# Squares of two state tiles moved from ACT to GpSimd, with a new order on every queue

## The chip, the cores and the metric

The kernel runs as one program on the 8 cores of a Trainium2 chip. Each core has five engines with an instruction queue of their own: TensorE (PE, matmuls; PEld is its weight load), VectorE (DVE), ScalarE (ACT), GpSimd (POOL) and SyncE (SP, which only issues DMAs here). The time is the device time of the slowest core, in microseconds (us), as the median of several runs.

## The reference, cut to what matters

One layer of a hybrid encoder: an RMSNorm, a combined input projection of 2560 columns, two mixers (a gated convolution of width 3, and an RG-LRU: a convolution of width 4, two block-diagonal gates and a linear recurrence), an output projection, a second RMSNorm, a squared-ReLU MLP of 4096 hidden columns and a final RMSNorm.

```python
hn = rms_norm(x, norm1_g)
g_b, g_c, x_a, x_l, g_l = split(hn @ w_in)            # 5 x 512 columns
out_a = g_b * conv3(g_c * x_a)
c_l = conv4(x_l) + b
r, i = sigmoid(c_l @ wa + ba), sigmoid(c_l @ wx + bx)
a = exp(-8 * r * softplus(a_param))
h_t = a_t * h_{t-1} + sqrt(1 - a^2) * i * c_l         # over 4096 frames of a stream
out_b = h * gelu(g_l)
x = x + concat([out_a, out_b]) @ w_out
x = x + relu(rms_norm(x, norm2_g) @ w_up)^2 @ w_down
y = rms_norm(x, norm_f_g)
```

There are 4 prompt streams of 4096 frames and 32 short streams of 64 frames, with a model width of 1024.

## The kernel before, in words

A core owns half a prompt stream (2048 rows) and four short streams (256 rows). The recurrence needs the state at the start of the half. Every core therefore also computes the recurrent branch alone for the first half of its stream, in four **state tiles** L0 to L3 of 512 rows, and a flag decides whether that state is used. Then come the **main tiles** M0 to M3 of 512 rows, which go through the whole layer, and the tile S with the short streams. The mixing order is L0, S, L1, L2, L3, M0, M1, M2, M3. The MLP of S runs among the mixing of L2, L3 and M0; the MLP of a main tile runs among the mixing of the next one.

State tiles arrive transposed, 128 channels by 512 rows, 8 blocks each, in two halves u=0, 1 of two 128x1024 slots. The function `hL` (DVE, line 1626) scales the blocks into `sb_hT`. The slots are then squared in place: `sqL` (ACT, L1007) does it, four operations of 128x1024 f32 a tile. `add` (POOL, L2534) adds the two slots of a half, `ss` (PE, L387) sums over the channels with a matmul by ones, and `rstd_ln`, `rstd_exp` (ACT, L1015, L1021) make the norm factor, by which `xb` (DVE) multiplies the projection. So no `xb` of a state tile can run before its squares, its two adds and its two `ss` are done. `x_load(t, u)` of a state tile is a DMA on ACT's queue; it waits for an earlier `ss`, since the slots are reused.

Names that the steps use. PE: `xl, gl, xa, gc, gb` are the projections (L404), `conv` the width-4 convolution as four f32 matmuls with diagonals (L448), `gate` (L455), `tp1, tp2` the transposes (L461), `out` (L487), `up` (L499), `down` (L522), `down_last` (L536). DVE: `tap` and `ya` (L1630) are convolution taps, `xcb` (L1755) a cast, `ig`, `b`, `scan` (L1784, L1778), `pb`, `mixa`, `mixb`, `res`, `sq`. ACT: `xc0` (L1055), `th` (L1065), `aa` (L1083), `a2` (L1089), `mult` (L1099), `ta` (L1104), `gelu` (L1078), `relu` (L1117), and `functions(...)`, a table load (L1025) before functions of another set. POOL: `head`, `tail`, `state_x`, `state_h`, `h0`, `pbh`, `pbt` and `fix0` copy a few columns, `sq` squares odd chunks of the MLP (all of them for S), and POOL also issues DMAs: `cast_in` (the 20 columns blocks of w_in, cast to bf16 on the way), `cast_wout`, `cast_ring` (the MLP weights, chunk by chunk, into a ring of slots) and `store`. SP issues `in_back` and `ring_back`, which write the cast weights to a scratch tensor `wscr`, and `ring_load` and `proj_load`, which read them back for later tiles. For the MLP of S the ring has four slots: `cast_ring(n)` for n from 4 on waits until `up(S, n-4)` is done and `ring_back(n-4)` has landed.

The order on each of the five queues is written out by hand at the end of each engine's function, call by call; there is no scheduler at run time. Each call waits on semaphores for its inputs, and what stands behind a waiting call on its queue waits too.

Of the kernel before, what the change touches and what calls it, by code (L numbers as in the profile page):

```python
# [66 lines left out]

CONV_PE = [(t, c) for t in LS for c in range(2)]
# [49 lines left out]
def build_program(plan=None):  # L118
# [19 lines left out]
    with ExitStack() as es:  # L138
# [72 lines left out]
        p_set, p_add, p_head, p_tail, p_h0, p_pbh, p_pbt, p_sox, p_soh, p_sq, p_fix = (sem("p_" + n) for n in ("set", "add", "head", "tail", "h0", "pbh", "pbt", "sox", "soh", "sq", "fix"))  # L211
# [157 lines left out]
        def tensor_program(eng):  # L369
# [185 lines left out]
            gate(L0, 1, 1, 5)
            xl(S, 0, 7)
            xl(S, 1, 2)
            xa(S, 0, 7)
            gate(L0, 2, 0, 6)
            gate(L0, 2, 1, 7)  # L560
            gc(S, 0, 2)
            gate(L0, 3, 0, 5)
            gl(S, 0, 4)
            gate(L0, 3, 1, 7)
            gate(S, 0, 0, 6)
            gate(S, 0, 1, 5)
            gate(S, 1, 0, 6)
            gate(S, 1, 1, 5)
            ss(L1, 0, 3)
            xl(S, 2, 5)  # L570
            gb(S, 0, 6)
            ss(L1, 1, 3)
            xa(S, 1, 7)
            gc(S, 1, 2)
            gl(S, 1, 6)
            xl(S, 3, 4)
            xl(L1, 0, 5)
            xl(L1, 1, 7)
            gb(S, 1, 6)
            xl(L1, 2, 4)  # L580
            for n in range(0, 2):
                ss(L2, n, 3)
            gate(S, 2, 0, 5)
            conv(L1, 0, 2)
            gate(S, 2, 1, 7)
            xl(L1, 3, 4)
            gate(S, 3, 0, 5)
            gate(S, 3, 1, 6)
            gate(L1, 0, 0, 7)
            gate(L1, 0, 1, 2)  # L590
            conv(L1, 1, 5)
            xa(S, 2, 6)
            halo("gc", 5)
            gate(L1, 1, 0, 2)
            gate(L1, 1, 1, 4)
            ss(L3, 0, 3)
            halo("xa", 2)
# [11 lines left out]
            ss(L3, 1, 3)  # L609
            xl(L2, 0, 6)  # L610
            xl(L2, 1, 4)
            out(S, 0, 6)
            conv(L2, 0, 4)
            out(S, 1, 6)
            tp2(S, 0, 4)
            xl(L2, 2, 3)
            xl(L2, 3, 5)
            gate(L2, 0, 0, 7)
            conv(L2, 1, 6)
            tp2(S, 1, 2)  # L620
            gate(L2, 0, 1, 4)
            xl(L3, 0, 5)
            xl(L3, 1, 4)
            gate(L2, 1, 0, 7)
            up(S, 0)
            tp1(M0, 0, 2)
            gate(L2, 1, 1, 7)
            up(S, 1)
            gate(L2, 2, 0, 6)
            gate(L2, 2, 1, 7)  # L630
# [3 lines left out]
            gate(L2, 3, 1, 7)  # L634
            conv(L3, 0, 6)
            tp1(M0, 1, 4)
            for n in range(4, 6):
                up(S, n)
            conv(L3, 1, 6)
            for n in range(6, 8):  # L640
                up(S, n)
            gate(L3, 0, 0, 7)
            gate(L3, 0, 1, 2)
            xl(L3, 2, 4)
            tp1(M0, 2, 7)
            xl(L3, 3, 2)
            gate(L3, 1, 0, 6)
            gate(L3, 1, 1, 5)
            up(S, 8)
            tp1(M0, 3, 2)  # L650
            for n in range(9, 11):
                up(S, n)
            xl(M0, 0, 6)
            xl(M0, 1, 7)
            xa(M0, 0, 5)
            for n in range(11, 13):
                up(S, n)
            gc(M0, 0, 6)
            gate(L3, 2, 0, 4)
            gate(L3, 2, 1, 2)  # L660
            gl(M0, 0, 7)
            up(S, 13)
            gate(L3, 3, 0, 5)
            gate(L3, 3, 1, 2)
            up(S, 14)
            gate(M0, 0, 0, 4)
            gate(M0, 0, 1, 5)
            up(S, 15)
            xl(M0, 2, 6)
            gate(M0, 1, 0, 5)  # L670
            gate(M0, 1, 1, 2)
            gb(M0, 0, 4)
            xa(M0, 1, 6)
            up(S, 16)
            gc(M0, 1, 5)
            up(S, 17)
            gl(M0, 1, 2)
            xl(M0, 3, 4)
            for n in range(18, 20):
                up(S, n)  # L680
            gate(M0, 2, 0, 6)
            up(S, 20)
            gate(M0, 2, 1, 4)
            gb(M0, 1, 3)
            xa(M0, 2, 4)
            gc(M0, 2, 6)
            up(S, 21)
            gate(M0, 3, 0, 7)
            gate(M0, 3, 1, 2)
            up(S, 22)  # L690
            gl(M0, 2, 5)
            up(S, 23)
            gb(M0, 2, 4)
            xa(M0, 3, 6)
            gc(M0, 3, 2)
            up(S, 24)
            gl(M0, 3, 6)
            gb(M0, 3, 4)
            for n in range(25, 27):
                up(S, n)  # L700
            out(M0, 0, 6)
            up(S, 27)
            out(M0, 1, 6)
            tp2(M0, 0, 2)
# [33 lines left out]
            gl(M1, 0, 7)
            xl(M1, 2, 6)
            for n in range(7, 10):  # L740
                down(M0, 0, n)
            gb(M1, 0, 7)
            down(M0, 0, 10)
            gate(M1, 2, 0, 6)
            gate(M1, 2, 1, 7)
            down(M0, 0, 11)
# [5 lines left out]
            down_last(M0, 0, 2)  # L752
            xl(M1, 3, 6)
            down_last(M0, 0, 3)
            gb(M1, 1, 6)
            for n in range(4, 6):
                down_last(M0, 0, n)
            xa(M1, 2, 4)
            gate(M1, 3, 0, 7)
            gc(M1, 2, 6)  # L760
            down(M0, 1, 0)
            gate(M1, 3, 1, 7)
            down(M0, 1, 1)
            gl(M1, 2, 6)
            gb(M1, 2, 7)
            for n in range(2, 4):
                down(M0, 1, n)
            xa(M1, 3, 6)
            for n in range(4, 6):
                down(M0, 1, n)  # L770
            gc(M1, 3, 7)
            gl(M1, 3, 6)
            down(M0, 1, 6)
            gb(M1, 3, 6)
# [12 lines left out]
            for n in range(1, 5):  # L787
                down_last(M0, 1, n)
            tp2(M1, 2, 6)
            down_last(M0, 1, 5)  # L790
            tp2(M1, 3, 4)
            for n in range(0, 15):
                up(M1, n)
            tp1(M2, 0, 7)
            for n in range(15, 18):
                up(M1, n)
            tp1(M2, 1, 7)
            up(M1, 18)
# [20 lines left out]
            gate(M2, 1, 1, 7)  # L819
            for n in range(1, 3):  # L820
                down(M1, 0, n)
            gc(M2, 0, 6)
            gl(M2, 0, 7)
            xl(M2, 2, 6)
            for n in range(3, 5):
                down(M1, 0, n)
            gb(M2, 0, 6)
            xa(M2, 1, 7)
            down(M1, 0, 5)
            gate(M2, 2, 0, 6)  # L830
            gate(M2, 2, 1, 7)
            down(M1, 0, 6)
# [3 lines left out]
            for n in range(7, 9):  # L836
                down(M1, 0, n)
            gb(M2, 1, 6)
            xa(M2, 2, 7)
            gate(M2, 3, 0, 6)  # L840
            down(M1, 0, 9)
            gate(M2, 3, 1, 6)
# [6 lines left out]
            gl(M2, 3, 7)  # L849
            gb(M2, 3, 6)  # L850
            down(M1, 0, 11)
            for n in range(0, 2):
                down_last(M1, 0, n)
            out(M2, 0, 6)
            down_last(M1, 0, 2)
            out(M2, 1, 6)
            down_last(M1, 0, 3)
            tp2(M2, 0, 5)
            out(M2, 2, 6)
            down(M1, 1, 0)  # L860
            tp2(M2, 1, 5)
            out(M2, 3, 6)
            for n in range(1, 3):
                down(M1, 1, n)
            tp2(M2, 2, 6)
            for n in range(3, 11):
                down(M1, 1, n)
            tp2(M2, 3, 5)
            down(M1, 1, 11)
            for n in range(0, 4):  # L870
                down_last(M1, 1, n)
            for n in range(0, 10):
                up(M2, n)
            tp1(M3, 2, 5)
            for n in range(10, 13):
                up(M2, n)
            tp1(M3, 3, 4)
            for n in range(13, 15):
                up(M2, n)
            xl(M3, 0, 4)  # L880
            xl(M3, 1, 5)
            xa(M3, 0, 7)
            for n in range(15, 19):
                up(M2, n)
# [2336 lines left out]
```

## Time and profile before

| | before |
|---|---|
| median of 3 runs | 906.1 us (903.92 to 906.14) |
| profiled execution | 905.6 us |
| its span, slowest core (core 0) | 904.1 us |
| spans of the 8 cores | 894.8 to 904.1 us |
| busy on core 0: PE, DVE, ACT, POOL | 839.1, 462.7, 408.1, 221.0 us |
| table loads on ACT | 54, 1.283 us each |

The span is from the first to the last instruction of one core; the profiled execution's own time is 1.5 us more. Busy times are averages over stages with different limits: PE is busy for 93% of the span, but the stretch up to about 245 us, in which the state tiles, S and M0 are mixed, has other limits than what follows.

### The profile page before, as it was taken

What the parts mean: (1) busy time and instruction counts of PE and PEld (TensorE: products, weight loads), DVE (VectorE), ACT (ScalarE), POOL (GpSimd) and SP (SyncE); (2) the same over time, 40 slices, a digit from 0 to 9 for tenths busy, and PEclk for the clock granted to TensorE, in tenths of its full rate; (3) what the DMA queues carried; (4) which work ended last, traced back from release to release, by engine and by line L of the source; (5) the groups of instructions that cost most, each with busy time, mean ns of one, the idle gap of its engine ahead of it and who ended that gap; (6) DMA issues with size and microseconds to landing.
All of it is one profiled execution on the core that took longest, in us unless ns stands there. A gap on an engine that the chain in (4) does not pass through costs nothing.

```text
span 904.1 us, 14264 instructions; the slowest of 8 cores (894.8 to 904.1 us)
## 1 busy us (share of the span) xinstructions
PE 839.1 (93%) x4168; PEld 399.8 (44%) x4168; DVE 462.7 (51%) x725; ACT 408.1 (45%) x667; POOL 221.0 (24%) x379
## 2 busy tenths in 40 slices
PE   2868799989899999999799999999999999999997
PEld 1433545545544444444344444444444444444443
DVE  4698788999723315531724555735436742321014
ACT  4675898787433315411435556213463520333011
POOL 6143313665224312111032202002233200033100
PEclk9988999999999999999999999999999999999999
DMA  9994577987677697788395453436465324564542
GB/s 208 211 215 125 119 251 151 195 150 149 154 197 186 134 218 171 160 200 186 103 317 186 164 187 120 158 105 211 155 182 153 110 79 140 166 208 152 170 132 93
DMA packets 74090, 150.76 MB, mean 167 GB/s; under 512 B 8608, under 2 KB 8736, under 8 KB 73248
## 3 DMA queue, kind: packets, MB, share of 16 engines
q1 hardware_dynamic: 54576, 99.18, 35.5%
q0 software_dynamic: 14832, 31.73, 21.1%
q10 hardware_dynamic: 4608, 18.96, 6.7%
q8 instruction: 36, 0.59, 0.3%
q14 instruction: 38, 0.31, 0.1%
HBM read 142.69 MB, written 31.52 MB: 193 GB/s over the span
## 4 chain that ended last, share of the span: by engine, by line
PE 78%; DMA 8%; DVE 6%; issue 5%; ACT 1%; POOL 1%; DVEq 0%; ACTq 0%; SPq 0%; POOLq 0%
PE ps L499 25%; PE ps L522 19%; PE ps L404 14%; PE ps L536 7%; PE ps L487 7%; DMA sb_ring<-wscr 3%; PE ps L448 2%; DMA sb_ring<-wall 2%; PE ps L387 2%; DMA wscr<-sb_ring 1%; DMA sb_xsl<-xl 1%; DVE sb_t_xc L1630 1%; PE ps L461 1%; PE ps L455 1%; DVE sb_t_i L1784 1%
## 5 line engine op out<-in xcount | busy, mean ns | idle before, releaser
L499 PE MATMUL ps<-sb_hT,sb_ring 128*128 128x512 bf16 (+1 forms) x896 | 175.6, 352 | 4.8 <-DMA sb_ring<-wscr 2.4
L1117 ACT ACTIVATE sb_rl<-ps 128x512 bf16<-128x512 f32 (+1 forms) x160 | 86.2, 553 | 134.5 <-PE ps L499 113.4
L404 PE MATMUL ps<-sb_hT,sb_ring 128*128 128x512 bf16 (+1 forms) x512 | 118.2, 382 | 10.1 <-DVE sb_t_xb L1735 3.8
L499 PEld LDWEIGHTS ps<-sb_hT,sb_ring 128*128 128x128 bf16 x896 | 87.2, 98 | 89.1 <-issue 11.1
L522 PE MATMUL ps<-sb_ring,sb_uT 128*128 128x512 bf16 x464 | 110.7, 379 | 1.4 <-ACT sb_rl L1117 1.1
L1028 ACT ACTIVATE sb_junk<-sb_xsl 128x1024 bf16<-128x1024 f32 x46 | 48.4, 1052 | 133.5 <-DVE sb_xsl L1622 129.2
L2625 POOL TENSOR_TENSOR sb_uT<-sb_rl 128x512 bf16<-128x512 bf16 x64 | 69.6, 1089 | 148.1 <-ACT sb_rl L1117 139.2
L1622 DVE TENSOR_TENSOR sb_xsl<-ps,sb_xsl 128x512 f32<-128x512 f32 (+1 forms) x48 | 41.2, 866 | 114.8 <-PE ps L536 86.5
L1622 DVE TENSOR_TENSOR sb_uT<-sb_rl 128x512 bf16<-128x512 bf16 x64 | 30.6, 485 | 110.3 <-ACT sb_rl L1117 99.0
L499 PE MATMUL ps<-sb_hT,sb_uS 128*128 128x512 bf16 x384 | 85.3, 379 | 0.0
L404 PEld LDWEIGHTS ps<-sb_hT,sb_ring 128*128 128x128 bf16 x512 | 50.5, 100 | 72.9 <-issue 21.4
L1025 ACT ACT_TABLE_LOAD x54 | 69.3, 1283 | 4.7 <-issue 3.6
L522 PEld LDWEIGHTS ps<-sb_ring,sb_uT 128*128 128x128 bf16 x464 | 45.2, 98 | 56.1 <-issue 2.0
L487 PE MATMUL ps<-sb_wout,sb_mix 128*128 128x512 bf16 x288 | 65.4, 379 | 2.4 <-DVE sb_xsl L1622 1.7
L1630 DVE SCALAR_TENSOR_TENSOR sb_t_xc<-sb_t_xb,sb_par,sb_t_xc 128x512 f32<-128x512 f32 (+1 forms) x84 | 63.1, 773 | 7.9 <-ACT sb_t_xc L1055 5.9
L522 PE MATMUL ps<-sb_uS,sb_uT 128*128 128x512 bf16 x272 | 61.1, 379 | 1.3 <-DVE sb_xsl L1622 1.1
L2528 POOL DMA_DIRECT2D sb_ring<-wall x64 | 36.1, 564 | 102.9 <-DMA wscr<-sb_ring 44.9
L499 PEld LDWEIGHTS ps<-sb_hT,sb_uS 128*128 128x128 bf16 x384 | 37.4, 98 | 44.6
L1622 DVE TENSOR_TENSOR sb_hT<-ps,sb_par 128x1024 bf16<-128x1024 bf16 x36 | 43.3, 1218 | 18.7 <-PE ps L461 17.1
L404 PE MATMUL ps<-sb_hT,sb_uT 128*128 128x256 bf16 (+1 forms) x256 | 47.4, 336 | 2.9 <-DVE sb_t_xb L1735 1.2
L487 PEld LDWEIGHTS ps<-sb_wout,sb_mix 128*128 128x128 bf16 x288 | 27.6, 98 | 36.5 <-issue 5.8
L2633 POOL DMA_DIRECT2D yp<-sb_xsl x10 | 5.6, 560 | 153.5 <-DVE sb_xsl L1630 153.5
(121 smaller groups left out, 1040.0 us busy)
## 6 DMA issues: line engine op xcount, KB each, us to landing
sb_ring<-wscr SPq DMA_DIRECT2D x168, 256.0 KB, 3.4
sb_uS<-wscr SPq DMA_DIRECT2D x116, 256.0 KB, 3.3
sb_ring<-wall POOLq DMA_DIRECT2D x68, 256.0 KB, 6.3
wscr<-sb_ring SPq DMA_DIRECT2D x68, 256.0 KB, 4.8
sb_xsl<-xp ACTq DMA_DIRECT2D x16, 512.0 KB, 5.8
sb_xsl<-xl ACTq DMA_DIRECT2D x6, 1024.0 KB, 10.9
yp<-sb_xsl POOLq DMA_DIRECT2D x10, 512.0 KB, 4.9
sb_uT<-wall POOLq DMA_DIRECT2D x16, 256.0 KB, 25.2
```

Source lines behind the costliest of these rows:

```text
L404: ins = mm(out=bank_ap(b, N), lhsT=w[:, kc * 128:(kc + 1) * 128], rhs=h_ap(t, False, kc, col0, N), start=(kc == 0), stop=(kc == 7))
L487: ins = mm(out=bank_ap(b), lhsT=mix[:, kc * 512 + j * 128:kc * 512 + (j + 1) * 128], rhs=wout[:, kc * 1024 + half * 512:kc * 1024 + (half ...
L499: ins = mm(out=bank_ap(b, t.N), lhsT=w[:, kc * 128:(kc + 1) * 128], rhs=h_ap(t, True, kc, 0, t.N), start=(kc == 0), stop=(kc == 7))
L522: ins = mm(out=bank_ap(b), lhsT=u_ap(q, 2 * kp + i, j * 128, 128), rhs=w[:, i * 512:(i + 1) * 512], start=(kp == 0 and i == 0), stop=False)
L536: ins = mm(out=bank_ap(b), lhsT=u_ap(q, 2 * kp + i, j * 128, 128), rhs=w[:, i * 512:(i + 1) * 512], start=False, stop=(kp == 15 and i == 1))
L1025: eng.preload_act_table_set(name)
L1028: eng.activation(out=junk[:], in_=x, func=AF.Square, accum_out=ss_).then_inc(done, 1)
L1117: eng.activation(out=rl[:, (k % 3) * 512:(k % 3) * 512 + t.N], in_=bank_ap(state["bank"]["up", t, fc], t.N), func=AF.Relu).then_inc(a_relu, 1)
L1622: return eng.tensor_tensor(out=out, in0=in0, in1=in1, op=op)
L1630: return eng.scalar_tensor_tensor(out=out, in0=in0, scalar=s, in1=in1, op0=op0, op1=op1)
L2528: eng.dma_start(out=ring_ap(n), in_=wall[CH_UP + (k if what == "up" else 32 + k), :, 0:1024]).then_inc(l_cast[ring_slot(n)], 16)
L2625: eng.tensor_tensor(out=u_ap(t, fc, 0, t.N), in0=r_, in1=r_, op=ALU.mult).then_inc(p_sq, 1)
```

## The change

1. The squares of L2 and L3 (the third and fourth state tile), eight operations of 128x1024 f32, are taken off ACT and done by POOL, with a new function `sqP` and a new semaphore. `add` of these tiles waits for it. L0 and L1 stay on ACT.
2. All five orders are rewritten. PE, DVE and SP issue the same operations as before in another order (267, 487 and 290 of 548, 629 and 380 calls stand at another place, by at most 10, 34 and 64 places). Some banks of PE's results change with it.
3. ACT issues the same operations but for the eight squares and the table loads: 54 before, 60 after (three more of the exp set, three more of the gelu set, one more of the log set, one fewer of the sqrt set).

```diff
+SQ_POOL = (L2, L3)
...
+            def sqP(t, u, i):
+
+                k = L_SLOT[t][u] + i
+                pool.wait_ge(v_hL, 8 * LS.index(t) + 4 * u + 2 * i + 2)
+                eng.tensor_tensor(out=xap(k), in0=xap(k), in1=xap(k), op=ALU.mult).then_inc(p_sqL, 1)
+
             def add(t, u):
 
                 k = L_SLOT[t][u]
-                pool.wait_ge(a_sqL, 4 * LS.index(t) + 2 * u + 2)
+                if t in SQ_POOL:
+                    pool.wait_ge(p_sqL, 4 * SQ_POOL.index(t) + 2 * u + 2)
+                else:
+                    pool.wait_ge(a_sqL, 4 * LS.index(t) + 2 * u + 2)
```

The stretches of the new orders that the prediction speaks of, as the calls follow each other:

```text
POOL before: head(S,0) cast_in 0-3 load_wbd cast_in 4-10 head(S,1) add(L0,0) add(L0,1) cast_in 11-16 ...
POOL after:  head(S,0) .. cast_in 0-3 load_wbd add(L0,0) add(L0,1) cast_in 4-6 tail(L0,0..1) head(S,1) cast_in 7-9
             tail(L0,2..3) cast_in 10-11 fix0(0) state_x(S,0) cast_in 12-14 fix0(1) state_x(S,1) add(L1,0) cast_in 15
             sqP(L2,0,0) sqP(L2,0,1) pbt(S,0) cast_in 16 fix0(2..3) add(L1,1) add(L2,0) h0(L0,0) cast_in 17-18 h0(L0,1)
             head(S,2..3) h0(L0,2) sqP(L2,1,0) sqP(L2,1,1) add(L2,1) h0(L0,3) cast_in 19 head(L1,0) pbh(S,1) cast_wout 0-3 ...
             cast_ring 0-1 head(L1,2..3) sqP(L3,0,0) tail(L1,0..2) state_x(S,2) sqP(L3,0,1) cast_ring 2 add(L3,0) pbh(S,2)
             tail(L1,3) state_x(S,3) cast_ring 3 sqP(L3,1,0) pbh(S,3) sqP(L3,1,1) pbt(S,2..3) add(L3,1) state_h(S,2) ...
ACT before:  .. th(S,0,1) sqL(L1,1,0) th(S,1,0) sqL(L1,1,1) th(S,1,1) x_load(L2,1) aa(S,0..1) [sqrt] mult(L0,0..1) ..
ACT after:   .. th(S,1,1) aa(S,1) [sqrt] mult(L0,0..1) a2(L0,2..3) x_load(L2,1) sqL(L1,1,0..1) a2(S,0) .. mult(S,0) a2(S,1)
             [log] rstd_ln(L1) [gelu] gelu(S,0..1) xc0(S,2) [sqrt] mult(S,1) xc0(S,3) x_load(L3,0..1) [exp] rstd_exp(L1)
             [log] rstd_ln(L2) [exp] th(S,2,0) ...
DVE before:  derive_a diagonals(0) derive_b derive_c hL(L0,0,0) hL(L0,0,1) hL(L0,1,0) hL(L0,1,1) diagonals(1) ..
DVE after:   derive_a derive_b derive_c hL(L0,0,0) hL(L0,0,1) diagonals(0..1) hL(L0,1,0) hL(L0,1,1) ..
SP before:   ring_back 0-1 store_state(S) in_back 12-13 ring_back 2-3 in_back 14,15,16,8,4,0,17,9,5,1,18,10,6
             ring_back 4-9 in_back 2 ring_back 10-31 in_back 19 ring_load 32-45 in_back 11,7,3 ring_load 46 ..
SP after:    ring_back 0 in_back 12-16 store_state(S) in_back 8,4,0 ring_back 1-5 in_back 17 ring_back 6-7 in_back 9
             ring_back 8-18 in_back 5,1 ring_back 19-26 in_back 18 ring_back 27-28 in_back 10,6 ring_back 29-30
             ring_load 32 ring_back 31 ring_load 33-42 in_back 2,19,11,7 ring_load 43-44 in_back 3 ring_load 45 ..
PE before:   .. up(M1,14) tp1(M2,0) up(M1,15) ..       after: .. up(M1,16) tp1(M2,0) up(M1,17) ..
SP before:   proj_load 20,21 ring_back 95 proj_load 22 ring_load 96 ..   after: proj_load 20 ring_back 93-95 ring_load 96-121 proj_load 21 ..
```

## Rows read from the trace of the kernel before

**Rows 1.** The view by core: span, mean granted clock of TensorE

```profile
core 0: 904.1 us, clock 0.986
```

**Rows 2.** Busy time by stretch, core 0 (header line names the columns)

```profile
core 0: us, PE busy (x) PEld busy (x) DVE busy (x) ACT busy (x) POOL busy (x), PEclk, DMA share, GB/s
...
55.00:103.00 48.00, 36.72 (x204) 19.16 (x202) 40.92 (x71) 33.93 (x53) 22.36 (x35) 0.91 0.68 160
103.00:145.00 42.00, 41.00 (x217) 22.12 (x218) 34.65 (x65) 35.94 (x61) 5.09 (x18) 0.96 0.61 177
145.00:245.00 100.00, 91.01 (x534) 49.74 (x533) 91.20 (x127) 73.91 (x124) 52.25 (x89) 1.00 0.81 163
500.00:905.00 405.00, 394.84 (x1896) 180.86 (x1894) 162.60 (x247) 139.18 (x230) 60.23 (x89) 1.00 0.47 149
```

**Rows 3.** The chain of waits, 0 to 160 us: start, length, what

```profile
46.10 2.88 issue
...
57.33 11.63 DMA sb_xsl<-xl
...
146.60 5.96 DMA wscr<-sb_ring
```

**Rows 4.** Timeline, POOL's adds and what DVE ran: start, length, instruction [idle before]

```profile
45.94 3.12 DVE L1755 CAST sb_t_i<-sb_t_xc 128x512 bf16<-128x512 f32 x1
46.37 2.36 POOL L2534 TENSOR_TENSOR sb_xsl<-sb_xsl 128x1024 f32<-128x1024 f32 x1
...
72.25 4.69 POOL L2534 TENSOR_TENSOR sb_xsl<-sb_xsl 128x1024 f32<-128x1024 f32 x2
72.75 2.00 DVE L1626 TENSOR_SCALAR sb_a_tA<-sb_a_pb,sb_par 128x256 f32<-128x256 f32 x1 [0.17 <-DVE sb_a_pb L1622]
74.86 2.36 DVE L1630 SCALAR_TENSOR_TENSOR sb_a_tA<-sb_a_pb,sb_par,sb_a_tA 128x256 f32<-128x256 f32 x1
```

**Rows 5.** Timeline of DVE, the same shapes with POOL idle

```profile
103.69 0.43 DVE L1755 CAST sb_t_i<-sb_t_xc 128x512 bf16<-128x512 f32 x1
...
105.56 0.35 DVE L1626 TENSOR_SCALAR sb_a_tA<-sb_a_pb,sb_par 128x256 f32<-128x256 f32 x1 [0.18 <-DVE sb_a_pb L1622]
106.03 0.48 DVE L1630 SCALAR_TENSOR_TENSOR sb_a_tA<-sb_a_pb,sb_par,sb_a_tA 128x256 f32<-128x256 f32 x1
```

**Rows 6.** The squares on ACT, 50 to 110 us: shapes, count, busy, mean ns

```profile
L1007 ACT ACTIVATE sb_xsl<-sb_xsl 128x1024 f32<-128x1024 f32 x10 | 10.4, 1059 | 0.2 <-DVE sb_hT L1626 0.2
```

**Rows 7.** Timeline of ACT around a table load

```profile
58.88 1.28 ACT L1025 ACT_TABLE_LOAD   x1
60.17 1.34 ACT L1099 ACTIVATE sb_t_i<-sb_t_i,sb_small 128x512 f32<-128x512 f32 x2
```

**Rows 8.** Timeline of DVE, 55 to 120 us: two of its waits

```profile
69.06 1.67 DVE L1626 TENSOR_SCALAR sb_hT<-sb_xsl,sb_par 128x512 bf16<-128x512 f32 x4 [2.60 <-DMA sb_xsl<-xl]
...
111.10 0.42 DVE L1622 TENSOR_TENSOR sb_a_pb<-ps,sb_a_tA 128x256 f32<-128x256 f32 x1 [2.30 <-PE ps L404]
```

**Rows 9.** Timeline of PE: waits that matter, in brackets

```profile
67.03 6.01 PE L404 MATMUL ps<-sb_hT,sb_ring 128*128 128x256 bf16 x24 [3.30 <-ACT sb_t_xb L1078]
...
77.71 3.21 PE L404 MATMUL ps<-sb_hT,sb_ring 128*128 128x512 bf16 x8 [3.79 <-DVE sb_t_xb L1735]
...
103.07 0.59 PE L455 MATMUL ps<-sb_t_i,sb_wbd 128*128 128x512 bf16 x2 [3.15 <-DVE sb_t_i L1755]
...
173.57 1.03 PE L499 MATMUL ps<-sb_hT,sb_ring 128*128 128x256 bf16 x8 [0.56 <-DMA sb_ring<-wall]
...
450.67 13.08 PE L499 MATMUL ps<-sb_hT,sb_ring 128*128 128x512 bf16 x48 [2.41 <-DMA sb_ring<-wscr]
...
480.72 0.61 PE L461 MATMUL ps<-sb_identb,sb_hb 128*128 128x128 bf16 x8 [1.44 <-DVE sb_hb L1626]
```

**Rows 10.** Timeline of POOL at the start

```profile
9.79 3.86 POOL L2516 DMA_DIRECT2D sb_uT<-wall  x7
...
13.75 2.39 POOL L2534 TENSOR_TENSOR sb_xsl<-sb_xsl 128x1024 f32<-128x1024 f32 x1
```

More of the change, by code:

```diff
@@ L643, in tensor_program @@
[L643 to L649, printed above, removed]
+            xl(L3, 3, 5)
+            gate(L3, 1, 0, 7)
+            gate(L3, 1, 1, 6)
             tp1(M0, 3, 2)
-            for n in range(9, 11):
+            for n in range(8, 10):
                 up(S, n)
[L653 to L656, printed above, removed]
+            xl(M0, 0, 5)
@@ L1144, in scalar_program @@
             derive_a()
-            x_load(S, 0)
             derive_b()
-            x_load(S, 1)
+            for n in range(0, 2):
+                x_load(S, n)
+            x_load(L1, 0)
             for n in range(0, 2):
@@ L1198, in scalar_program @@
                 a2(L0, n)
+            x_load(L2, 1)
             for n in range(0, 2):
-                a2(S, n)
-            for n in range(2, 4):
-                mult(L0, n)
+                sqL(L1, 1, n)
+            a2(S, 0)
+            mult(L0, 2)
+            ta(S, 1)
+            mult(L0, 3)
             mult(S, 0)
-            x_load(L3, 0)
-            mult(S, 1)
+            a2(S, 1)
+            functions("natural_log_exp_and_others")
+            rstd_ln(L1)
             functions("gelu_apprx_tanh_and_others")
@@ L1895, in vector_program @@
             for n in range(0, 2):
+                diagonals(n)
+            for n in range(0, 2):
                 hL(L0, 1, n)
-            diagonals(1)
             scale1(S, 0)
@@ new lines, in vector_program @@
+            ya(M0, 0, 0)
+            xcb(M0, 1)
+            b(L3, 1)
+            for n in range(2, 4):
+                ig(L3, n)
+            scan(L3, 0)
+            for n in range(1, 3):
+                ya(M0, 0, n)
+            xb(M0, 2)
+            mixa(M0, 0)
+            ig(M0, 0)
+            scan(L3, 1)
+            b(L3, 2)
+            scan(L3, 2)
+            b(L3, 3)
+            ig(M0, 1)
+            tap(M0, 2, 1)
+            fix(0)
+            pb(M0, 1)
+            for n in range(2, 4):
+                tap(M0, 2, n)
@@ new lines, in vector_program @@
+            ya(M1, 0, 0)
+            tap(M1, 2, 2)
+            sq(M0, 30)
+            ig(M1, 0)
+            tap(M1, 2, 3)
+            xcb(M1, 2)
+            for n in range(1, 3):
+                ya(M1, 0, n)
+            mixa(M1, 0)
+            ig(M1, 1)
+            pb(M1, 1)
+            epi(M0, 0, 0)
+            xb(M1, 3)
+            epi(M0, 1, 0)
+            ig(M1, 2)
+            for n in range(1, 4):
+                tap(M1, 3, n)
+            for n in range(2, 4):
+                epi(M0, n, 0)
@@ L2460, in vector_program @@
             sq(M3, 8)
+            for n in range(0, 3):
+                y(M2, n)
             sq(M3, 10)
@@ L2678, in pool_program @@
             for n in range(0, 2):
[L2679 removed]
+                sqP(L2, 1, n)
+            add(L2, 1)
+            h0(L0, 3)
+            cast_in(19)
             head(L1, 0)
[L2681 to L2682 removed]
+            pbh(S, 1)
+            for n in range(0, 4):
+                cast_wout(n)
+            pbt(S, 1)
             head(L1, 1)
[L2684 to L2688 removed]
+            for n in range(0, 2):
+                state_h(S, n)
@@ L2696, in pool_program @@
+            state_x(S, 3)
+            cast_ring(3)
+            sqP(L3, 1, 0)
+            pbh(S, 3)
+            sqP(L3, 1, 1)
+            for n in range(2, 4):
+                pbt(S, n)
+            add(L3, 1)
+            state_h(S, 2)
+            head(L2, 0)
+            state_h(S, 3)
+            for n in range(0, 2):
+                h0(L1, n)
+            head(L2, 1)
+            h0(L1, 2)
+            tail(L2, 0)
             for n in range(2, 4):
-                tail(L1, n)
+                head(L2, n)
@@ L2731, in pool_program @@
-            sq(S, 4)
-            cast_ring(11)
-            sq(S, 5)
+            head(L3, 1)
+            sq(S, 1)
+            pbh(M0, 0)
+            for n in range(7, 9):
+                cast_ring(n)
+            for n in range(2, 5):
+                sq(S, n)
+            h0(L2, 0)
+            head(L3, 2)
+            tail(L3, 0)
+            cast_ring(9)
+            sq(S, 5)
+            h0(L2, 1)
+            for n in range(10, 12):
+                cast_ring(n)
+            tail(L3, 1)
@@ L2776, in pool_program @@
-            for n in range(18, 20):
+            head(M0, 2)
+            pbt(M0, 1)
+            cast_ring(21)
+            tail(M0, 2)
+            h0(L3, 1)
+            head(M0, 3)
+            for n in range(17, 19):
                 sq(S, n)
+            tail(M0, 3)
+            cast_ring(22)
             for n in range(2, 4):
                 h0(L3, n)
+            pbh(M0, 2)
+            sq(S, 19)
+            pbt(M0, 2)
+            for n in range(23, 27):
+                cast_ring(n)
@@ L2878, in pool_program @@
             sq(M1, 17)
+            pbh(M2, 0)
             sq(M1, 19)
-            for n in range(0, 2):
-                tail(M2, n)
-            h0(M1, 3)
             sq(M1, 21)
@@ L2964, in pool_program @@
             sq(M3, 31)
-            store(M2, 3)
+            for n in range(2, 4):
+                store(M2, n)
+            pbt(M3, 3)
         def sync_program(eng):
@@ L3093, in sync_program @@
+            for n in range(93, 96):
+                ring_back(n)
+            for n in range(96, 122):
+                ring_load(n)
+            proj_load(21)
+            ring_load(122)
+            for n in range(22, 25):
                 proj_load(n)
-            ring_back(95)
-            proj_load(22)
-            for n in range(96, 120):
+            for n in range(123, 129):
                 ring_load(n)
-            proj_load(23)
-            for n in range(120, 122):
+            for n in range(25, 27):
+                proj_load(n)
```

1885 lines of the change are left out of this document (913 added, 972 removed).

## Prediction

> **What bounds the kernel now.** I read the view by core first: core 0 is the slowest, at a clock of 0.986, so its trace is the one to argue from [rows 1]. The view by stretches comes next. From 500 us on PE is busy for 394.84 of 405.00 us, so nothing but PE's own gaps can be won there. In 145 to 245 us both PE (91.01 of 100) and DVE (91.20) are nearly full, and in 103 to 145 us PE is (41.00 of 42). Only in 55 to 103 us is there room: PE 36.72, DVE 40.92 and ACT 33.93 of 48.00 us [rows 2]. The change puts its eight squares into 55 to 115 us. The chain of waits then says what the chain hangs on there. Three of its pieces there are called "issue" and are over 2 us long; the longest, 2.88 us, stands in the rows [rows 3]. The timeline shows what they are. While POOL runs an `add` (2.36 us), DVE stands in one instruction: a cast takes 3.12 us where the same shape takes 0.43 with POOL idle, a TENSOR_SCALAR 2.00 for 0.35, a tap 2.36 for 0.48 [rows 4, 5]. So a POOL operation of 128x1024 f32 is a stop of DVE, and three such stops lie on the chain already.
>
> **The sum, part by part.** It is made against the profiled execution, 905.6 us, which lies 0.5 us under the median of 906.1.
>
> *Eight squares on POOL.* The kernel has none of 128x1024 on POOL; the nearest row is the add of the same size, 2.36 us (4.69 for two) [rows 4]. A square reads one tensor twice, so I take the same 2.36. The three freezes shown cost DVE 3.12-0.43 = 2.69, 2.00-0.35 = 1.65 and 2.36-0.48 = 1.88 us, 2.07 in the mean. Eight make 16.6 us. From above the bound is 8 x 2.69 = 21.5 us, from below 0, if each square met an idle DVE.
>
> The Trainium skill, in SBUF — State Buffer, "Who interferes with whom", says that a GpSimd operation and a DVE one contend for a shared port pair only where DVE works in a 2-port mode or reads two SBUF operands; one with a single SBUF input outside these modes passes. By that rule `xb` and `pb`, which read PSUM, would run beside a square, and the sum of freezes would be some 2 us smaller. The three frozen shapes of this case [rows 4] agree with the rule. No row used here shows an exempt one.
>
> What covers these 16.6 us? DVE's waits in 55 to 118 us: 2.60 us for the load of the second half of L2 and 2.30 us for PE before `pb(S,3)` [rows 8], and three shorter ones of 0.9 to 1.8 us, which I do not count fully: say 2 of their 3.8. That makes 6.9. Further, PE waits 3.15 us before `gate(L1,2,0)` for a cast that stood behind the add of L3's second half at 99.7 us [rows 9]. In the new order that add comes only after `pb(S,3)`, so this hole closes, but the squares of L3 come in its place. I give back 3 us. The rest, 16.6 - 6.9 - 3 = 6.7 us, would be late at `out(S,0)` (118 us in the trace of before); the new order of DVE takes `xb(S,2)` and `xb(S,3)` ahead of S's second gated channel, so PE's two waits of 3.30 and 3.79 us there close in part [rows 9], worth perhaps 2 us. I take +4.7. After 103 us PE has 1.0 of 42 us free, so the delay isn't made good. From both sides: -4 (the waits close and the freezes hide) to +15.
>
> *ACT.* Eight squares at 1.059 us go, 8.5 us in all [rows 6]. Six more table loads come, 6 x 1.28 = 7.7 us [rows 7]. ACT has 14 of 48 us free in 55 to 103 us [rows 2]. So ACT gains nothing, and I take 0. One place could cost: four loads now stand among `gelu(S,1)` and `th(S,2,0)`, two of them between `rstd_ln(L1)` and `rstd_exp(L1)`, 2.6 us plus two gelus, on which `xb(L1,0)` waits. `xb(L1,0)` is behind the freezes on DVE anyway; without this cover it would be late by up to 3 us. Bounds -2 to +3.
>
> The Trainium skill, in ScalarE: Activation LUTs, "What ACT_TABLE_LOAD costs", gives a load about 1.28 us and a drain of about 1.38 us besides. By that the six loads would cost 16 us instead of 7.7. In this trace the load runs from 58.88 to 60.16 and the next activation begins at 60.17, and I go by that [rows 7].
>
> `x_load(L2,1)` moves behind the sqrt load, two `mult` and two `a2`, which wait for `ig` behind two squares. It would be issued some 2 to 3 us later than at 57.33. Its landing took 11.63 us and is on the chain [rows 3]; what DVE does meanwhile is delayed by the same freezes, so this is inside the +4.7. The casts of w_in are moved later, to about 60 to 80 us for the last, so this load shares the DMA with fewer. I put nothing on that.
>
> *Start.* DVE builds the diagonals after the first four `hL`, not before, which brings the first squares forward by 0.4 us at most. POOL does both adds of L0 before `cast_in` 4 to 10, seven issues of 3.86 us ahead of the add at 13.75 us [rows 10]. The add can start when its squares end, near 12.9 us, 0.8 us earlier. I take -1.0; bounds 0 (the weights of the first projection land no earlier) and -3 (the DMA is freer without the seven casts). The casts 4 to 6 are wanted by 43 us and now issued near 20, which their landing allows only narrowly: +2 at worst.
>
> *SP's queue.* Seven `in_back` that ran before `ring_back(4)` now stand between ring backs 5 and 29. Each `cast_ring(n+4)` waits for the return of n, 5.96 us at 146.60 [rows 3], and PE waits for such casts already, 0.56 us once [rows 9]. The DMA is busy at 0.81 in this stretch [rows 2]. Less is in the queue when the ring starts, so the first returns are quicker, the later slower. I take +0.5; bounds -2 and +7.
>
> *From 245 us on.* `tp1(M2,0)` comes after two more `up` of 1.7 us, so PE's wait of 1.44 us for it goes. `proj_load` 21 and 22 leave the place ahead of `ring_load(96)`, for which PE waits 2.41 us [rows 9]; one issue less is about 0.4 us. Moved `y`, `fin`, `store` and `store_state(M3)` run beside PE or before the last half tile's store. I take -1.2; bounds -3 and +2.
>
> Sum: +4.7 + 0 - 1.0 + 0.5 - 1.2 = +3.0 us. On the median that is **909.1 us**; its own range is 904 to 915.
>
> **The rivals.**
> *The new order wins (faster).* The three holes of PE in 55 to 103 us, 3.30, 3.79 and 3.15 us, end in a wait for DVE or ACT work that the order controls [rows 9]. If squares fall where DVE waits, freezes cost 16.6 - 9 - 3 = 4.6 us and half of the three holes (5.1) closes, with -2 at the start and -2 in the tail: 906.1 - 4.5 = 901.6 us. Against it: POOL's queue takes the squares in pairs, at once when `hL` is done and DVE has its next scaling ready, so they rarely meet an idle DVE. Chance 0.30.
> *They cancel.* The L3 squares come where PE is nearly full (41.00 of 42) and DVE is not (34.65), so half of their freezes cost nothing: 906 us. Chance 0.22.
> *The ring loop becomes the bound (slower).* Place: `up(S,6)` to `up(S,31)`. A ring back behind an `in_back` lands 1 to 1.5 us later, because 256 KB at the 163 GB/s of this stretch take 1.6 us [rows 2]; with seven of them and four slots in a loop, PE stands about 7 us. It decides once a cast lands later than PE's 0.56 us of today allows. Time: 906.1 + 3.0 + 6 = 915 us. Chance 0.10.
> *Forecast.* Chance 0.38.
>
> Slower by over 0.3% (2.7 us; about what can be told from no change) has 0.48, within 0.22, faster 0.30. The range for 8 in 10 reaches into the faster case and over the ring case: 899 to 917 us.
>
> **What would show it.** Right: eight POOL TENSOR_TENSOR of about 2.36 us more under one new line; for each a DVE instruction of 2 to 3 us beside it; DVE's busy time in 0 to 245 us up by over 10 us with equal counts; `out(S,0)` begins later than 118.3 us by 3 to 5; the chain has more "issue" pieces; 60 table loads at 1.28. Wrong: DVE shapes at their usual length beside the squares; the first `up` of M0 no later than 251.6 us, which would say that the order has paid for the freezes; PE waits for `sb_ring<-wall` of several us, which would be the ring rival; or a later start of `xa(S,0)` because its weights land late.

## The result: 909.7 us, slower than before by 0.5%

| | before | after |
|---|---|---|
| median | 905.4 us (903.9 to 906.1, 5 runs) | 909.7 us (908.2 to 911.6, 5 runs) |
| ratio to before | | 1.0051 (95%: 1.0035 to 1.0066) |
| profiled execution, its span | 905.6, 904.1 us | 909.6, 908.1 us |
| busy PE, DVE, ACT, POOL | 839.1, 462.7, 408.1, 221.0 us | 834.1, 477.0, 406.9, 240.5 us |
| first matmul of `out(S,0)`, median of 8 cores | 117.9 us | 127.6 us |

The forecast was 909.1 us in a range of 899 to 917. The total was met, but two of its terms were wrong by more than the sum, in opposite directions. The mark to follow through all runs is the first matmul of `out(S,0)`, which the prediction had put 3 to 5 us later. It is 9.7 us later. On the chip of the first four experiments cores 4 to 7 had a lower granted clock with every kernel (before took 914.5 us there), so for these four I read differences to before on that chip and the spans of cores 0 to 3.

The page of after, its first part:

```profile
PE 834.1 (92%) x4089; PEld 402.0 (44%) x4168; DVE 477.0 (53%) x725; ACT 406.9 (45%) x665; POOL 240.5 (26%) x387
```

The slowest core is core 6, at a granted clock of 0.980 (core 0 of before had 0.986 [rows 1]).

Busy time by stretch of core 6 of after, for [rows 2] (PE, PEld, DVE, ACT, POOL busy, then clock, DMA share, GB/s):

```profile
55.00:103.00 48.00, 34.94 (x139) 17.72 (x139) 46.05 (x62) 25.90 (x39) 36.09 (x47) 0.86 0.70 146
103.00:145.00 42.00, 35.72 (x215) 19.16 (x220) 35.45 (x60) 29.98 (x52) 12.01 (x18) 0.87 0.50 154
145.00:245.00 100.00, 91.17 (x536) 51.76 (x545) 92.76 (x131) 79.61 (x130) 51.95 (x87) 1.00 0.76 162
...
500.00:905.00 405.00, 396.15 (x1880) 182.61 (x1916) 167.82 (x252) 144.21 (x239) 56.93 (x90) 1.00 0.50 150
```

In 55 to 103 us DVE went from 40.92 to 46.05 of 48 us, while it finished fewer instructions (62 for 71). PE got 5 us less done in the next stretch, which [rows 2] had as nearly full. So the delay is there by 145 us. From 500 us on next to nothing has changed.

The timeline of core 6 of after shows the worst place. `hL(L3,...)` are four scalings of 128x512 on DVE, and PE waits for the last at `halo`, which projects L3's last two rows:

```profile
93.92 2.00 POOL L2548 TENSOR_TENSOR sb_xsl<-sb_xsl 128x1024 f32<-128x1024 f32 x1 [2.98 <-DVE sb_hT L1636]
...
96.58 1.89 POOL L2548 TENSOR_TENSOR sb_xsl<-sb_xsl 128x1024 f32<-128x1024 f32 x1
96.71 8.26 DVE L1636 TENSOR_SCALAR sb_hT<-sb_xsl,sb_par 128x512 bf16<-128x512 f32 x4
...
99.02 2.35 POOL L2557 TENSOR_TENSOR sb_xsl<-sb_xsl 128x1024 f32<-128x1024 f32 x1
...
102.78 1.91 POOL L2548 TENSOR_TENSOR sb_xsl<-sb_xsl 128x1024 f32<-128x1024 f32 x1
...
105.12 0.99 PE L437 MATMUL ps<-sb_hT,sb_uT 128*128 128x2 bf16 x32 [7.21 <-DVE sb_hT L1636]
```

A square, an add and a square follow each other on POOL, with small copies between them, and four instructions of DVE take 8.26 us; with POOL on tiny memsets (a run below) four of them take 2.34. PE stands 7.21 us. In and behind this hole the granted clock is at the lower of its two levels part of the time (1.2 instead of 2.4 GHz), as the fine windows of the same core say (column after the five engines):

```profile
90.00:100.00 10.00, 7.86 (x30) 3.57 (x29) 8.05 (x10) 6.46 (x12) 7.01 (x12) 1.00 1.03 154
100.00:110.00 10.00, 4.63 (x68) 3.19 (x70) 9.90 (x12) 3.28 (x6) 4.66 (x6) 0.51 1.05 247
110.00:120.00 10.00, 9.18 (x53) 5.45 (x52) 6.13 (x11) 6.91 (x13) 3.00 (x3) 0.81 0.35 132
```

### The profile page after: what moved, and what is told of

It reads as the page before. It is cut to its first block, busy times and chain, and to the rows that moved or that the text cites. A ratio compares the mean times of both kernels' runs of the same rounds, so it can differ in the third digit from the quotient of the medians.

```text
span 908.1 us, 14193 instructions; the slowest of 8 cores (900.8 to 908.1 us)
## 1 busy us (share of the span) xinstructions
PE 834.1 (92%) x4089; PEld 402.0 (44%) x4168; DVE 477.0 (53%) x725; ACT 406.9 (45%) x665; POOL 240.5 (26%) x387
## 4 chain that ended last, share of the span: by engine, by line
PE 74%; DVE 7%; issue 6%; DMA 5%; ACT 3%; POOL 2%; DVEq 0%; ACTq 0%; SPq 0%; POOLq 0%
PE ps L500 20%; PE ps L523 19%; PE ps L405 14%; PE ps L537 7%; PE ps L488 7%; PE ps L449 3%; PE ps L388 2%; DMA sb_xsl<-xp 2%; DMA ys<-sb_xsl 1%; PE ps L462 1%; PE ps L456 1%; DVE sb_xsl L1632 1%; DVE sb_t_xc L1640 1%; DVE sb_a_tA L1640 1%; DMA yp<-sb_xsl 1%
## 5 line engine op out<-in xcount | busy, mean ns | idle before, releaser
L500 PE MATMUL ps<-sb_hT,sb_ring 128*128 128x512 bf16 (+1 forms) x881 | 173.0, 349 | 5.5 <-DMA sb_ring<-wscr 2.5
L405 PE MATMUL ps<-sb_hT,sb_ring 128*128 128x512 bf16 (+1 forms) x497 | 113.8, 375 | 5.4 <-DVE sb_mix L1632 1.8
L1632 DVE TENSOR_TENSOR sb_uT<-sb_rl 128x512 bf16<-128x512 bf16 x64 | 33.9, 535 | 117.9 <-ACT sb_rl L1115 107.0
L1023 ACT ACT_TABLE_LOAD x60 | 77.0, 1283 | 10.4 <-PE ps L388 5.2
L1053 ACT ACTIVATE sb_t_xc<-sb_t_xb,sb_par 128x512 f32<-128x512 f32 (+1 forms) x28 | 21.2, 779 | 46.4 <-DVE sb_t_xb L1745 45.2
```

The costliest lines, as they stand in the source:

```text
L405: ins = mm(out=bank_ap(b, N), lhsT=w[:, kc * 128:(kc + 1) * 128], rhs=h_ap(t, False, kc, col0, N), start=(kc == 0), stop=(kc == 7))
L500: ins = mm(out=bank_ap(b, t.N), lhsT=w[:, kc * 128:(kc + 1) * 128], rhs=h_ap(t, True, kc, 0, t.N), start=(kc == 0), stop=(kc == 7))
L1023: eng.preload_act_table_set(name)
L1632: return eng.tensor_tensor(out=out, in0=in0, in1=in1, op=op)
```

## The experiments

All times are compared with the kernel before on the same chip. `out(S,0)` is the median over 8 cores of its first matmul, in one profiled execution of each kernel; the same kernel twice gave 127.6 and 128.1 us, and 115.6 and 115.1, so half a microsecond there means nothing. "c0-3" is the median span of cores 0 to 3 against before.

| run | `out(S,0)`, us | time against before |
|---|---|---|
| before | 117.9 | |
| after; again | 127.6; 128.1 | +4.3; +4.0 us (1.0048, 1.003 to 1.0066) |
| orders of after, squares on ACT | 115.6 | 908.9 for 914.5 (c0-3: -10.3) |
| the same, repeated | 115.1 | -9.0 (0.9899, 0.9878 to 0.992) |
| orders of before, squares on POOL | 130.9 | +13.8 (1.0145, 1.0118 to 1.0171; c0-3: +14.1) |
| early part of after, late of before | 128.3 | +12 (c0-3: +10.4) |
| early part of before, late of after | 118.6 | 1.001 (0.9992 to 1.0028; c0-3: -1.6) |
| only L2 on POOL | 123.7 | 0.999 (0.9977 to 1.0002) |
| only L3 on POOL | 118.8 | 0.9946 (0.9915 to 0.9977) |
| short squares on POOL | 109.4 | 890.5 and 892.2 for 906.2 |
| 20 memsets for a square (0.7 us) | 110.1 | 0.9849 (0.9826 to 0.9871) |
| 54 memsets for a square (2.0 us) | 112.3 | 0.9859 (0.9785 to 0.9933) |
| squares on ACT, one table load less | 115.0 | 0.9893 (0.9874 to 0.9911) |

### Squares or orders?

First run: the orders of after, squares on ACT.

```diff
-SQ_POOL = (L2, L3)
+SQ_POOL = ()
 (ACT)  sqL(L1, 1, 1)
+       sqL(L2, 0, 0); sqL(L2, 0, 1)
 ...    xc0(S, 2)
+       sqL(L2, 1, 0); sqL(L2, 1, 1)
 ...    th(L1, 0, 1)
+       sqL(L3, 0, 0); sqL(L3, 0, 1)
 ...    ta(S, 2)
+       sqL(L3, 1, 0)
 ...    th(L1, 1, 1)
+       sqL(L3, 1, 1)
 (POOL) all sqP taken out
```

> The kernel after with its orders on PE, DVE, SP and POOL, but the eight squares of L2 and L3 back on ACT (two behind sqL(L1,1,1), two behind xc0(S,2), two behind th(L1,0,1), one behind ta(S,2) and one behind th(L1,1,1)). Theory F (the squares on GpSimd stop DVE, and that is what out(S,0) is late by: 129.2 us after, 118.3 before): out(S,0) comes back to 118 to 122 us, DVE's busy time falls from 477 us to near 463, and the time is 901 to 903, since the late part of the new orders stays ahead (the last block of out(M0) is 8.1 us later after, the end only 4.0 us). Theory O (the new order of the first 130 us costs the time by itself, by late weights, table loads or DVE's order): out(S,0) stays at 126 us or later and the time is 908 to 911. Between them, both share: 904 to 907.

`out(S,0)` came at 115.6 us, even ahead of before and of what theory F had expected, and DVE's busy time fell to 458.9 us. Theory F holds, and the orders are no burden but a gain.

Second run: the orders of before, with `sqP(t,u,0)` and `sqP(t,u,1)` ahead of each `add(t,u)` of L2 and L3 on POOL and their `sqL` gone from ACT.

> The kernel before with its own orders, only the eight squares of L2 and L3 taken from ACT and done by POOL, each pair straight ahead of its add. Theory F: DVE's busy time goes up by 12 to 16 us, out(S,0) comes 6 to 10 us later than 118.3, and the time is 911 to 915, because nothing of the new orders gives it back. Theory O: the squares cost little by themselves (ACT gains 8.5 us and DVE waits anyway): 904 to 907.

It took 928.3 us, +13.8, and `out(S,0)` came at 130.9. So the eight squares cost 13 us in either order (130.9 - 117.9, and 128.1 - 115.1), net of what ACT is spared. That is more than theory F had expected (6 to 10); theory O falls.

### Early or late part?

Third and fourth run: on each queue one kernel's calls to a point near 250 us (PE at `up(M0,0)`, DVE at `res(M0,0)`), the other's from there.

> The kernel after up to the last block of out(M0) (near 250 us) on every queue, then the orders of before. Theory: the two parts add. The early part of after costs 8 us at that point, the late part of after gives 3 to 4 back; so here nothing is given back and the time is 912 to 914. Rival: what is given back is slack that any order after 250 us would find (PE ran into waits for DMA in 300 to 450 us that were there because it was early); then 909 to 910.

> The kernel before up to the last block of out(M0) (near 250 us) on every queue, squares on ACT, then the orders of after. If the parts add: 901 to 903, faster than both kernels. If what is given back is slack of the late start (the rival of the run before): 905 to 906.5, no change.

The third kernel was 10.4 us slower than before on cores 0 to 3, more than either expectation (6 to 8, or 3 to 4), and the fourth gained next to nothing, as its rival had said. To see why, I split the traces at the last matmul of `out(M0)`, the last of `out(M1)` and the first of `out(M2)` (median of cores 0 to 3 of each core's difference); ahead of the last two marks PE has the same calls behind it in both orders. From `out(M1)` to `out(M2)` the late orders of before take 142.7 us (before), 142.6 (second run) and 143.2 (third); those of after take 137.1 (after), 139.1 (fourth), 138.5 (first) and 137.8 (its repeat). So the late part is worth some 4.5 us in these. The fourth run still won nothing, because the stretch across the seam, `out(M0)` to `out(M1)`, took 186.0 us where both whole kernels take 183.5; the third run had the same loss, 185.7. By these marks the parts add, but a splice has a price of its own that neither theory had. Waits of PE between 430 and 600 us, before (core 1), then after (core 2), show where most of it lies:

```profile
PE ps L461 <- DVE sb_xsl L1622: 2.5, 1, 2.5
PE ps L461 <- DVE sb_hb L1626: 1.2, 1, 1.2
```

```profile
PE ps L462 <- DVE sb_hb L1636: 1.6, 1, 1.6
```

The 2.5 us behind `res` stand on all 8 cores of before and on none of after. With them goes a dip of the granted clock: 0.93 in 430 to 450 us on core 1 of before, 1.00 on core 2 of after. The wait for `sb_ring<-wscr` [rows 9] does not go: core 0 has 2.4 us of it before and 3.1 after. And the gain isn't the same everywhere. The wait for `sb_hb` is 3.5 to 4.4 us on cores 5 to 7 of after, and the stretch gives them at most 1.1 us; over all 8 cores its median goes from 142.1 to 138.5 us. In the fastest kernel below (short squares) it takes 142.5 us on cores 0 to 3, as in before, with waits of 2.1 to 4.7 us for `sb_hb` there.

### Which squares?

After once more, then with half of the squares on ACT at the places of the first run.

```diff
-SQ_POOL = (L2, L3)
+SQ_POOL = (L2,)        (sixth run)
+SQ_POOL = (L3,)        (seventh run)
```

> The kernel after, unchanged, beside the next three on one chip. Both theories: 3.5 to 6 us over the kernel before in the same rounds, out(S,0) 8 to 11 us later than in the kernel before.

> The kernel after with the four squares of L3 back on ACT and those of L2 on POOL. Theory E (each square costs alike: eight cost 12 to 13 us at out(S,0), so 1.6 us each): out(S,0) 5 to 7 us earlier than after, the time near that of before, -2 to +1 us. Theory P (what counts is the place: the squares of L3 hold DVE in hL(L3,1) while PE stands 7.21 us at halo for it, the squares of L2 meet covered time): out(S,0) 9 to 12 us earlier than after, the time 4 to 6 us under before, like with no squares on POOL.

> The kernel after with the four squares of L2 back on ACT and those of L3 on POOL. Theory E: as the run before, out(S,0) 5 to 7 us earlier than after, the time -2 to +1 us from before. Theory P: out(S,0) at most 3 us earlier than after, the time 2 to 5 us over before; PE's wait for sb_hT at halo stays at 6 us or more.

After came as expected (+4.0 us, `out(S,0)` 10.2 us later than before). Of the other two, neither theory is right as stated. Against 115.1 us with none on POOL, L2's four cost 8.6 us and L3's four 3.7; their sum, 12.3, is near the 13.0 of all eight. L3's are the cheap ones, although the wait of 7.2 us at `halo` is still there with L3 alone. DVE loses the same beside both: its busy time (median of 8 cores) is 460.3 us with no squares on POOL, 467.8 with L2's and 467.5 with L3's. What differs is which waits PE has there anyway. With no squares on POOL, and with L2's alone, PE waits for `ss` of L3 (first line, no squares on POOL, core 2); with L3's on POOL this wait is gone on all 8 cores, and so is one of 1.2 to 1.4 us for ACT at `gate`. So the hole of 7.2 us takes the place of 4.4 to 4.6 us and adds some 2.7 to the path. L2's squares open a hole where there was little: PE waits 1.7 us for a `pb` of S with no squares or L3's alone, and 4.9 us with L2's on seven of 8 cores (second line, only L2, core 2).

```profile
95.69 3.75 PE L388 MATMUL ps<-sb_xsl,sb_gfb 128*128 128x512 f32 x4 [3.23 <-POOL sb_xsl L2823]
```

```profile
82.70 1.87 PE L405 MATMUL ps<-sb_hT,sb_uT 128*128 128x256 bf16 x8 [4.86 <-DVE sb_a_pb L1870]
```

L2's squares fall in 55 to 80 us, where DVE is busy all the time in after (25.00 of 25.00 us on core 6). The times say the same less sharply: only L2 is 1.3 us under before (inside theory E), only L3 4.9 us under (outside both).

### What in a square costs the time?

```diff
             def sqP(t, u, i):
-                eng.tensor_tensor(out=xap(k), in0=xap(k), in1=xap(k), op=ALU.mult).then_inc(p_sqL, 1)
+                eng.tensor_tensor(out=xap(k)[:, 0:64], in0=xap(k)[:, 0:64], in1=xap(k)[:, 0:64], op=ALU.mult).then_inc(p_sqL, 1)
             def add(t, u):
-                ... in0=xap(k), in1=xap(k + 1), op=ALU.add)
+                ... in0=xap(k), in1=xap(k), op=ALU.mult)      (L2 and L3)
```

> The kernel after, all orders and waits as they are, but sqP squares only 64 of its 1024 columns, and the add of L2 and L3 squares one slot instead of adding two (the sum of squares of the other slot is left out, so the norm factor of L2 and L3 has other values). It takes eight operations of 1.9 us off POOL and puts nothing on ACT. Theory F (what the squares cost is the time in which they hold DVE and delay the adds): 5 to 9 us under before, out(S,0) at 112 to 118 us, at least as early as with the squares on ACT. Theory O (orders of after or the absence of work to hide behind): 2 us or more over before.

`out(S,0)` came at 109.4 us, 5.7 us ahead of the version with the squares on ACT, and the kernel took 890.5 and 892.2 us, 15 us under before and well beyond the 5 to 9 expected. So the squares cost up to 5.7 us where they were, and up to 18.7 where they went. Both figures hold up to 1.8 us that aren't the squares': in this run and the next two the four adds of L2 and L3 are shorter by 0.4 to 0.5 us each, as they read one slot. DVE is full in this run too, but with work. Core 0 of it, the same stretch as above:

```profile
55.00:103.00 48.00, 41.95 (x269) 23.89 (x272) 46.09 (x83) 36.92 (x58) 28.63 (x51) 0.99 0.86 182
```

It has the DVE time of after (46.05 us) for 83 instructions instead of 62, and PE's clock is at 0.99 instead of 0.86.

The next two leave `add` as in the last run and put tiny operations in the square's place, to hold POOL's queue but not DVE.

```diff
-                eng.tensor_tensor(out=xap(k), in0=xap(k), in1=xap(k), op=ALU.mult).then_inc(p_sqL, 1)
+                for z in range(19):            # 53 in the second of the two
+                    eng.memset(scr[:, q0 + z:q0 + z + 1], 0.0)
+                eng.memset(scr[:, q0 + 19:q0 + 20], 0.0).then_inc(p_sqL, 1)
```

> The kernel after with each 128x1024 square of L2 and L3 on POOL replaced by twenty memsets of 128x1 on POOL (a memset of this size takes 0.10 us in the trace, so about 2 us, the length of a square), and the add of L2 and L3 squaring one slot as in the run with short squares (the squares of the other slot are left out). POOL is as long busy as in the kernel after, but hardly touches memory. Theory H (a square costs because DVE stands beside it): out(S,0) near 109 to 112 us as with short squares, the time 12 us or more under before. Theory Q (a square costs because it holds POOL's queue, and with it the adds, the norm factors and the small copies behind it): out(S,0) 120 us or later and the time 0 to 4 us over before. In between: shares in proportion.

Twenty memsets ran in 0.7 us together, not 2. The run speaks for H (110.1 us), but with a third of the load. The last run put that right.

> As the run with twenty memsets, which turned out to take 0.7 us together and not 2: now 54 memsets of 128x1 (bf16, on data that nobody reads) for each square, at the 0.035 us apiece that that run showed about 1.9 us, as long as a square; the add of L2 and L3 squares one slot (the squares of the other are left out). Theory H (DVE's standstill beside the square is the cost): out(S,0) at 110 to 113 us and the time 11 us or more under before. Theory Q (POOL's occupied queue is the cost): out(S,0) at 120 us or later, the time within 4 us of before.

Timeline of core 2 of the run with 54 memsets:

```profile
54.92 2.03 POOL L2809 MEMSET sb_scr<- 128x1 bf16 x53 [1.13 <-DVE sb_hT L1871]
...
55.51 0.34 DVE L1871 TENSOR_SCALAR sb_a_tA<-sb_a_pb,sb_par 128x256 f32<-128x256 f32 x1
55.77 1.61 DVE L1875 SCALAR_TENSOR_TENSOR sb_t_xc<-sb_t_i,sb_t_xc 128x512 f32<-128x512 f32 x3
```

POOL is busy for 2.03 us and DVE goes through at full speed, three SCALAR_TENSOR_TENSOR in 1.61 us. In after, beside a square, two of them took 3.00:

```profile
57.29 1.89 POOL L2548 TENSOR_TENSOR sb_xsl<-sb_xsl 128x1024 f32<-128x1024 f32 x1 [0.43 <-DVE sb_hT L1636]
57.33 3.00 DVE L1640 SCALAR_TENSOR_TENSOR sb_t_xc<-sb_t_i,sb_t_xc 128x512 f32<-128x512 f32 x2
```

`out(S,0)` came at 112.3 us, within what H expected, and the time is 10.9 us under before by the medians (12.8 by the ratio, with a wide interval), at its edge. Holding POOL's queue costs at most 2.9 us (112.3 - 109.4); one cast of DVE that the memsets held for 1.6 us (last section) is in it. Holding DVE costs the other 15.8 (128.1 - 112.3), of which up to 1.8 may be the adds'.

### The repeat, and one table load less

> The same kernel as the first run (orders of after, all squares on ACT), again, for its ratio to the kernel before. If the two dies run alike here: out(S,0) 115 to 117 us and 898 to 901 us, 5 to 7 us under before. Rival: the gain seen in the first run belonged to that chip; then 904 or more.

897.5 us for 906.5: 1.0% faster than before and about 1.5% faster than after, and more than the 5 to 7 us that I had expected.

```diff
 (ACT)  rstd_ln(L1)
+       rstd_exp(L1)
        functions(gelu) gelu(S,0) gelu(S,1) xc0(S,2) functions(sqrt) mult(S,1) xc0(S,3) x_load(L3,0) x_load(L3,1)
-       functions(exp)
-       rstd_exp(L1)
        functions(log) rstd_ln(L2) functions(exp) th(S,2,0)
```

> The kernel of the run before this one with rstd_exp(L1) moved up to stand right behind rstd_ln(L1), which takes one table load (of the exp set) away: 59 loads for 60. Theory T (ACT is near the path before out(S,0), as the 6.4 us say that the squares on ACT cost there against short squares, so the added table loads cost too): out(S,0) 1 to 3 us earlier and the time 1 to 3 us less than the run before. Rival (table loads fall into ACT's waits, as the prediction took it): no difference beyond 1 us.

896.8 us, `out(S,0)` at 115.0 for 115.1: the rival holds. One load of 1.283 us more or less at this place costs nothing. These two are the fastest kernels that compute the whole layer, and they can't be told apart.

## Why the prediction came out as it did

At `out(S,0)`, from 117.9 us: the new orders with squares on ACT give 2.8, ACT without squares gives another 5.7, POOL's held queue takes 2.9, DVE's standstill 15.8 (PE's lower clock in and behind the holes is part of it; the two weren't tried apart). That makes 128.1, as the repeat of after has it. Behind that mark the orders give some 6 us more (below).

*The freezes, 8 x 2.07 = 16.6 us.* Right in size: DVE's busy time is 477.0 us in after and 460.4 with the same orders and the squares on ACT (slowest cores), at equal counts. That this is 16.6 to the digit is chance: by the medians of 8 cores it is 17.0 us, and 14.3 in the repeat of after. A square takes 1.95 us (median of 8), less than the 2.36 of an add [rows 4] that I had taken.

*The cover, 6.9 + 3 + 2 us.* This is the step that failed. I had counted waits of the old order as cover for the new one. Of these, the wait for the load of L2 [rows 8] is not there in the new order, and the one before `pb(S,3)` isn't either (0.15 us on core 6). DVE's longest wait for PE now stands before `pb(S,2)`: with the squares on ACT it is 3.5 to 4.6 us on the 8 cores, with the squares on POOL 1.8 to 3.4. So it covers some 1.4 us and not its length, because PE depends on DVE and is late by the same standstill: on core 6 this wait ends at 101.44 us without the squares on POOL and at 114.20 with them. From 55 us to `out(S,0)` DVE is idle for 8.2 us in the one and 6.7 in the other (median of 8 cores): of the 16.6 us, 1.5 met an idle DVE. PE's holes went the same way. The one ahead of `gate(L1,2,0)` closed, and the 7.21 us at `halo` opened instead. The squares on POOL cost 18.7 us, where I had 6.7 (+4.7 is this less 2 us for the new order). With the orders' 2.8 taken off, as my term had them in it, that is 15.9, at the upper bound of +15 where I had expected a third of it. The fall of PE's clock around the holes (0.96 in before, 0.87 in after, in 103 to 145 us) has no term in the sum at all.

*ACT, 0.* The loads do cost nothing (60 at 1.283 us, as predicted; the run with 59 is no faster). But "ACT gains nothing" was wrong by 5.7 us (3.9 if all of the adds' 1.8 is in it), outside its bound of -2: work taken from ACT in 55 to 118 us does come out at `out(S,0)`, although ACT had 14 of 48 us free [rows 2]. Loads and squares can't be offset by their lengths; they stand at different places.

*Start, -1.0.* The first add begins 0.7 us earlier on core 6 (13.04 us for 13.75 on core 0 of before), but the first `ss` starts at 16.2 us in after and 16.3 in before (medians of 8 cores). No gain. The 2.8 us of the orders arise between 55 and 118 us; which call gives them was not tested.

*SP's queue, +0.5.* PE's waits for `sb_ring<-wall` in 145 to 245 us stay small: two cores of after have one, 1.7 us at most, four of before, 1.1 at most. `out(S,0)` to the last `out(M0)` is 1.8 to 2.3 us shorter in after (median of 8 cores), 0.4 of it because one `up` fewer stands ahead of the mark. The ring rival is off the table.

*From 245 us on, -1.2.* It is about -4. The waits that I had named stay: the one for `sb_hb` (1.6 us on core 2, up to 4.4 on core 5) and the one for `sb_ring<-wscr`. The one for `sb_xsl`, 2.5 us, which I had not named, is what went.

Sum by what was measured: +9.7 at `out(S,0)`, -2 to `out(M0)`, -4 to `out(M2)`, together about +4; forecast +3.0. That the total was right is luck: an error of 12 us on the squares (18.7 for 6.7) met errors of 6 us on ACT and 5 us on the orders (-3.7 forecast with the 2 us above, -8.8 measured). Of the rivals, the one that cancels had a true piece (L3's squares cost 3.7 us, L2's 8.6), and the one in which the order wins was right about the order (9 us with the squares on ACT) and wrong about the squares.

## To carry to other kernels

Before you subtract a wait from a delay, look at what it waits for: if that comes from an engine which the delay reaches too, the wait covers little (1.4 us of 4.2 here). And take the waits from the order that will run, not from the one that is replaced. Price an operation on GpSimd by what DVE has to do beside it, not by its own length on an idle queue. And when moves and a new order come in one change, judge them apart: here the order was worth 9 us and the move threw away 13.

## What the hardware showed that was not expected

What stands still beside a POOL operation of 128x1024 f32 depends on where DVE reads. In the run with only L3 on POOL, core 0, in the midst of two adds:

```profile
60.70 5.58 POOL L2819 TENSOR_TENSOR sb_xsl<-sb_xsl 128x1024 f32<-128x1024 f32 x2 [1.84 <-ACT sb_xsl L1146]
61.86 0.42 DVE L1870 TENSOR_TENSOR sb_mix<-ps,sb_a_tA 128x256 bf16<-128x256 f32 x1 [1.28 <-PE ps L405]
62.20 1.93 DVE L2032 TENSOR_TENSOR_SCAN sb_t_i<-sb_t_xb,sb_small,sb_t_xc 128x512 f32<-128x512 f32 x1
```

The tensor_tensor with one operand from PSUM takes its usual 0.42 us inside the adds, on all 8 cores of this run; the scan with SBUF operands takes 1.93 for its usual 1.2 to 1.3. This agrees with the Trainium skill, SBUF — State Buffer, "Who interferes with whom": an operation with a single SBUF input outside the 2-port modes does not contend with GpSimd.

Memsets of 128x1 hold DVE for nothing in most places, but one cast was held for the whole burst, at the same place on all 8 cores (shown: core 2 of the run with 54 memsets; its usual length is 0.43 us). Why this instruction and not the others stays open:

```profile
88.35 1.81 POOL L2809 MEMSET sb_scr<- 128x1 bf16 x53
...
88.44 2.04 DVE L2000 CAST sb_t_i<-sb_t_xc 128x512 bf16<-128x512 f32 x1
```
